# Experts' weights cast to bf16 through DRAM and loaded by SyncE, and four buffers of gathered rows, in a conv and mixture-of-experts step on 8 cores

## The chip, the cores and the metric

The kernel runs on the 8 cores of one Trainium2 chip. Each core takes one prompt sequence of 2048 tokens and 16 sample sequences of 4 tokens, with its own copy of all weights in DRAM; the cores exchange nothing. The metric is the device time in microseconds of the slowest core.

## What is computed

One layer of a hybrid trunk, in float32 at the interfaces:

```python
h = rmsnorm(x) * (1 + sc1) + sh1                  # adaLN; sh, sc, gt from silu(c) @ w_ada
b_a, c_a, h_a, v_b, g_b, mg_a, mg_b = split(h @ w_in)
y_a = (b_a * dwconv3(c_a * h_a)) @ w_out_a
y_b = silu(layernorm(dwconv31(v_b * sigmoid(g_b)) + bias)) @ w_out_b
x = x + gt1 * ((sigmoid(mg_a) * y_a + sigmoid(mg_b) * y_b) @ w_o)
h2 = rmsnorm(x) * (1 + sc2) + sh2
# MoE: top-1 of 4 groups, top-2 of its 4 experts; 16 experts, hidden width 256
x = x + gt2 * sum_e combine[e] * ((silu(h2 @ w1[e]) * (h2 @ w3[e])) @ w2[e])
y = rmsnorm(x)
```

D is 1024, there are 2112 tokens per core. Each expert has three weight blocks of 128 x 2048 float32 (1 MB each), `w1_d`, `w3_d` and `w2_d` in DRAM.

## The kernel before

Tokens go in five passes of 448, 448, 448, 448 and 320 (`PASSES`, `LAST` is pass 4, which holds the sample tokens). Matmuls are in bf16.

Stage one projects for mixer B and pass 0 of mixer A. Then the **long convolution** (width 31) runs as 16 channel groups of matmuls (L482 to L494), fed by `remap_in`, SBUF-to-SBUF copies that SyncE (SP) issues in two rounds. Stage two is `short(P)` for passes 1 to 4: mixer A's projections, with one block of the `w_ada` matmuls (`mod(hb)`) after every second projection; each block is a cast load into one of four `ring` buffers. Stage three runs pass by pass (`gate`, `ya`, `yb`, `wo`), and `beside(P, s)` threads the second norm, the router and the ranking of the previous pass between its matmuls. In it, `x2_ev` writes x in `xb`, SP stores it to `x2s` in two halves (L1630), and `apply2` (VectorE, L1139) overwrites `xb` in place, so it waits for the store of its pass to land; for the sample pass it writes to another buffer and doesn't wait. `rows_out` turns the normed rows to token order: PE transposes, ScalarE copies to one of two `hrow`, SP stores to `h2rows` (L1609). `ids_out` scatters token numbers to `slotid` from GpSimd (POOL).

Stage four is the **loop over 16 experts**, each with a capacity of CAP = 416 slots. `ex_turn` (L649) transposes the gathered rows `xsb` to `hE`; `ex_hidden` (L661, L665) does w1 and w3; `ex_out` (L678) does w2; ScalarE and VectorE put half each of the result into one of two `yrow`, and SP stores it to `yslots` (L1645). PE's order is turn(ex+1), out(ex), hidden(ex+1). Then `gather`, `combine` and the last norm.

Loads that cast float32 to bf16 are all issued by POOL: `w_ada`, `w_in`, `w_out`, `w_o`, and the experts' weights, straight into SBUF, in five slots of three tiles `wA`, `wB`, `wC` (NWS = 5). SP issues the rest. Each of the two has one ring over the core's 16 DMA engines: q0 is POOL's, q1 SP's. Every engine runs its program in order, and `on.wait_ge(signal, tag)` holds the whole program of that engine. POOL's order in the loop is:

```python
load_slots(0); load_slots(1)
for ex in range(NE):
    if ex + 2 < NE:
        load_slots(ex + 2)                   # 4 indirect DMAs, after exT of ex
    if ex + NWS < NE:
        on.wait_ge(mm, ("y", ex, 3, 1))      # the last matmul of expert ex
        load_expert(ex + NWS)                # 3 casting DMAs, 512 KB each as bf16
```

Experts 0 to 2 are loaded by POOL once stage three has passed the gates of pass 3 and its x2 store has landed, 3 and 4 after the gates of pass 4.

## Time and profile before

| | us |
|---|---|
| median of 3 runs (1047.54 to 1109.14) | 1048.71 |
| the profiled execution | 1045.57 |
| its span, on its slowest core (core 6) | 1043.5 |
| spans of the eight cores | 1019.9 to 1043.5 |
| PE / DVE / ACT / POOL busy | 754.4 / 456.6 / 338.7 / 206.4 |
| loop over experts, first to last wC matmul | 680.5 to 945.4 |

The profile is of one execution on its slowest core; times in it are from the start of the span. PE is TensorE's matmuls, DVE is VectorE, ACT ScalarE, POOL GpSimd, SP SyncE. Bytes of a DMA are counted as it writes them, so a cast from float32 counts half of what it reads. DMA share is the mean busy share of the 16 DMA engines.

### The profile page before, as it was taken

Reading aid. Unit: us, or ns where it says so; the run is one execution under the profiler, and the core shown is the slowest. Engines: PE = TensorE matmul, PEld = TensorE weight load, DVE = VectorE, ACT = ScalarE, POOL = GpSimd, SP = SyncE. Lnnn points to the kernel's source line nnn. Section 1 sums busy time; section 2 is a strip of 40 time slices with the busy share of each in tenths; the row PEclk is TensorE's granted clock in tenths of the full one; section 3 lists DMA queues with packets and bytes.
Section 4 is the critical chain, followed back from the end, with each engine's and each line's share of the span. In section 5 each row is a group of like instructions: output and inputs, shape, how many; then the busy total and the mean of one; then the engine's idle time right before and its main releaser. Section 6 shows DMA issues by size and latency. Waiting matters only on the chain.

```text
span 1043.5 us, 14536 instructions; the slowest of 8 cores (1019.9 to 1043.5 us)
## 1 busy us (share of the span) xinstructions
PE 754.4 (72%) x4975; PEld 430.8 (41%) x4982; DVE 456.6 (44%) x1029; ACT 338.7 (32%) x557; POOL 206.4 (20%) x253
## 2 busy tenths in 40 slices
PE   0488899979799999899888822486285585792652
PEld 0233454445464545354354512254153343451541
DVE  1346436463134474553645534144052333341666
ACT  1467325643122435334345151022021121221331
POOL 2300000201200002020021302542242242303730
PEclk9998999989899999999899855598697788896666
DMA  9999210599990107229038994378998997754685
GB/s 183 208 251 145 62 23 1 84 197 208 191 196 1 71 1 102 76 41 136 1 42 167 149 105 111 100 160 195 237 184 174 170 177 159 156 171 120 188 302 227
DMA packets 52977, 142.69 MB, mean 137 GB/s; under 512 B 16898, under 2 KB 27010, under 8 KB 49698
## 3 DMA queue, kind: packets, MB, share of 16 engines
q0 software_dynamic: 26752, 74.29, 40.9%
q1 hardware_dynamic: 26146, 67.40, 24.3%
q8 instruction: 43, 0.70, 0.3%
q14 instruction: 36, 0.29, 0.1%
HBM read 153.74 MB, written 36.42 MB: 182 GB/s over the span
## 4 chain that ended last, share of the span: by engine, by line
PE 41%; DMA 34%; DVE 9%; issue 6%; POOL 5%; ACT 3%; DVEq 0%; SPq 0%; another core or an unknown queue 0%; ACTq 0%; POOLq 0%
PE ps_all L409 17%; DMA xsb<-h2rows,idt 14%; DMA x2s<-xb 6%; PE ps_all L678 4%; DMA ring<-w_ada 4%; DMA early<-w_ada 3%; DMA h2rows<-hrow 3%; PE ps_all L494 3%; POOL xsb L1522 2%; PE ps_all L649 2%; DVE xb L1139 2%; PE ps_all L624 2%; PE ps_all L608 2%; PE ps_all L598 2%; PE ps_all L701 1%
## 5 line engine op out<-in xcount | busy, mean ns | idle before, releaser
L409 PE MATMUL ps_all<-hT,w1b 128*128 128x448 bf16 (+1 forms) x800 | 159.4, 360 | 15.4 <-ACT hT L736 11.4
L409 PE MATMUL ps_all<-hT,wg 128*128 128x448 bf16 (+1 forms) x640 | 127.6, 354 | 4.9 <-ACT sig L828 4.9
L649 PE MATMUL ps_all<-identB,xsb 104*128 104x104 bf16 x512 | 40.1, 247 | 108.0 <-DMA xsb<-h2rows,idt 99.4
L409 PEld LDWEIGHTS ps_all<-hT,w1b 128*128 128x128 bf16 x800 | 80.4, 102 | 86.8 <-issue 30.0
L1497 POOL DMA_INDIRECT slotid<-tok,six x38 | 36.6, 963 | 297.3 <-DVE six L1261 135.8
L917 ACT ACTIVATE yrow<-ps_all 104x512 bf16<-104x512 f32 x64 | 38.2, 597 | 160.5 <-PE ps_all L678 160.5
L409 PEld LDWEIGHTS ps_all<-hT,wg 128*128 128x128 bf16 x640 | 64.0, 102 | 59.4 <-issue 10.2
L649 PEld LDWEIGHTS ps_all<-identB,xsb 104*128 104x128 bf16 x512 | 34.4, 118 | 115.7 <-issue 113.3
L1522 POOL DMA_INDIRECT xsb<-h2rows,idt x64 | 70.3, 1099 | 42.9 <-issue 24.5
L1361 DVE COPY hE<-ps_all 128x832 bf16<-128x832 bf16 x64 | 36.3, 587 | 96.8 <-PE ps_all L649 95.2
L828 ACT ACTIVATE sig<-ps_all 128x448 bf16<-128x448 f32 (+1 forms) x80 | 40.9, 518 | 110.0 <-PE ps_all L409 98.3
L624 PE MATMUL ps_all<-merged,wo 128*128 128x448 bf16 (+1 forms) x320 | 60.5, 350 | 13.8 <-ACT hrow L856 12.2
L678 PE MATMUL ps_all<-wC,aT 128*104 128x512 bf16 x256 | 64.4, 409 | 0.8 <-DVE aT L1368 0.8
L1383 DVE CAST yrow<-ps_all 104x512 bf16<-104x512 f32 x64 | 44.2, 691 | 20.2 <-PE ps_all L678 20.2
L661 PE MATMUL ps_all<-hE,wA 128*128 128x416 bf16 x256 | 51.6, 345 | 0.9 <-DVE hE L1361 0.9
L665 PE MATMUL ps_all<-hE,wB 128*128 128x416 bf16 x256 | 51.1, 343 | 0.0
L1368 DVE TENSOR_TENSOR aT<-ps_all,slb 128x416 bf16<-128x416 f32 x32 | 18.9, 592 | 72.6 <-PE ps_all L665 72.6
L1544 POOL DMA_INDIRECT gat<-yslots,six x38 | 39.7, 1044 | 50.6 <-DMA yslots<-yrow 39.3
L624 PEld LDWEIGHTS ps_all<-merged,wo 128*128 128x128 bf16 x320 | 31.5, 100 | 41.1 <-issue 15.5
L1107 DVE TENSOR_TENSOR mtmp<-ps_all,sig 128x448 f32<-128x448 f32 (+1 forms) x40 | 23.8, 596 | 54.7 <-PE ps_all L598 49.4
L701 PE MATMUL ps_all<-dgA,gat 112*128 112x112 bf16 x224 | 22.0, 279 | 33.2 <-DMA gat<-yslots,six 27.1
L678 PEld LDWEIGHTS ps_all<-wC,aT 128*104 128x104 bf16 x256 | 34.2, 139 | 25.0 <-issue 7.4
(215 smaller groups left out, 1143.0 us busy)
## 6 DMA issues: line engine op xcount, KB each, us to landing
yslots<-yrow SPq DMA_DIRECT2D x16, 832.0 KB
ring<-w_ada POOLq DMA_DIRECT2D x20, 512.0 KB, 12.4
wA<-w POOLq DMA_DIRECT2D x16, 512.0 KB, 12.0
wB<-w POOLq DMA_DIRECT2D x16, 512.0 KB, 16.5
wC<-w POOLq DMA_DIRECT2D x16, 512.0 KB, 22.0
xs<-xT SPq DMA_DIRECT2D x4, 1792.0 KB, 13.4
xb<-xT SPq DMA_DIRECT2D x4, 1792.0 KB, 17.1
x2s<-xb SPq DMA_DIRECT2D x8, 896.0 KB, 18.9
```

What stands on the lines that cost most here:

```text
L409: x = pe.matmul(PS(b, P.n), wt[:, kc, j * 128:(j + 1) * 128], hT[P.idx][:, kc, :], start=(kc == 0), stop=(kc == NDC - 1))
L624: x = pe.matmul(PS(b, P.n), wo[m // 2][:, kc, (m % 2) * 128:(m % 2 + 1) * 128], merged[:, kc, 0:P.n], start=(kc == 0), stop=(kc == NDC - 1))
L649: x = pe.transpose(pv[:, j * CAP + t * TP:j * CAP + (t + 1) * TP], xsb[s][:, t, (2 * q + j) * 128:(2 * q + j + 1) * 128], identB[0:TP, 0:TP])
L661: x = pe.matmul(PS(b1, CAP), wA[slot][:, kc, f * 128:(f + 1) * 128], hE[s][:, kc, :], start=(kc == 0), stop=(kc == NDC - 1))
L665: x = pe.matmul(PS(b3, CAP), wB[slot][:, kc, f * 128:(f + 1) * 128], hE[s][:, kc, :], start=(kc == 0), stop=(kc == NDC - 1))
L678: x = pe.matmul(ps_all[0:TP, b, :], aT_[s][:, f, t * TP:(t + 1) * TP], wC[slot][:, f, h * 512:(h + 1) * 512], start=(f == 0), stop=(f == 1))
L828: act.activation(out=dst, in_=PS(ring.bank["gate", P.idx, half, m], P.n), func=AF.Sigmoid).then_inc(*ad.mark(("gate", P.idx, half, m)))
L917: act.activation(out=yrow[ex % 2][:, t, 0:512], in_=ps_all[0:TP, ring.bank["y", ex, t, 0], :], func=AF.Copy).then_inc(*ad.mark(("y", ex, t)))
L1383: dve.tensor_copy(yrow[ex % 2][:, t, 512:1024], ps_all[0:TP, ring.bank["y", ex, t, 1], :]).then_inc(*vd.mark(("y", ex, t)))
L1497: pool.indirect_dma_start(out=idt_d[:, :], out_offset=bass.IndirectOffsetOnAxis(ap=six[k][0:rows, gt:gt + 1], axis=0), in_=tok[0:rows, gt: ...
L1522: pool.indirect_dma_start(out=xsb[ex % 2][:, t, :], out_offset=None, in_=rows_d[:, :], in_offset=bass.IndirectOffsetOnAxis(ap=idt[0:TP, ex ...
L1544: pool.indirect_dma_start(out=gat[i % 2][0:rows, ti, k, :], out_offset=None, in_=ys_d[:, :], in_offset=bass.IndirectOffsetOnAxis(ap=six[k] ...
```

## The change

Each expert's weights are first cast by POOL from DRAM to a bf16 copy in DRAM, `wx_d`. POOL issues experts 0 to 4 once `remap_in` has landed (beside the long convolution), 5 to 10 after `halo` of pass 3 (end of its issues for stage two), and 11 to 15 in stage three, after the third gate block of passes 1, 2 and 3. `load_expert` moves to SP and loads from `wx_d` without a cast, at the places in SP's order that the diff shows; it waits for the casts of its pair of experts. The gathered rows get four buffers instead of two; the two new ones lie where the norm's and router's tiles were, so the first gathers into them wait for the last pass's row transposes and merge. POOL's loop then holds only gathers.

```diff
+    wx_d = nc.dram_tensor("wexp", [3 * NE, 128, 2048], BF16).ap()
-        xsb = [al("xsb%d" % i, [TP, 4, 1024], BF16, off=aU + 8192 * i) for i in range(2)]
+        NXS = 4
+        xsb = [al("xsb%d" % i, [TP, 4, 1024], BF16, off=o_) for i, o_ in enumerate((aU, aU + 8192, aS, aS + 8192))]
+        CASTS = {1: (11, 13), 2: (13, 15), 3: (15, 16)}
...
+            def cast_expert(ex):
+                for k, w_ in enumerate((w1_d, w3_d, w2_d)):
+                    pool.dma_start(out=wx_d[3 * ex + k], in_=w_[ex]).then_inc(*landed("cast", ex // 2).mark(3 * (ex % 2) + k))
...
             halo(PASSES[0])
+            for g in range(4):
+                on.wait_ge(landed("remap_in", 1, g), 0)
+            for ex in range(5):
+                cast_expert(ex)
             on.wait_ge(mm, ("cvbs", 15))
             for hb in range(8, 12):
                 load_mod(hb)
...
             halo(PASSES[3])
+            for ex in range(5, 11):
+                cast_expert(ex)
...
             for P in PASSES[1:]:
-                if P.idx == LAST:
-                    on.wait_ge(mm, ("gate", 3, 1, 7))
-                    for h in range(2):
-                        on.wait_ge(landed("x2st", 3, h), 0)
-                    load_expert(0)
-                    load_expert(1)
-                    on.wait_ge(mm, ("ya", 3, 7))
-                    load_expert(2)
+                if P.idx < LAST:
+                    on.wait_ge(mm, ("gate", P.idx, 0, 2))
+                    for ex in range(*CASTS[P.idx]):
+                        cast_expert(ex)
                 ids_out(PASSES[P.idx - 1])
-            on.wait_ge(mm, ("gate", LAST, 1, 7))
-            load_expert(3)
-            load_expert(4)
             ids_out(PASSES[LAST])
...
-                on.wait_ge(mm, ("exT", ex - 2, 3) if ex >= 2 else ("yb", LAST, 7))
+                if ex >= NXS:
+                    on.wait_ge(mm, ("exT", ex - NXS, 3))
+                elif ex >= 2:
+                    on.wait_ge(mm, ("row", NTT - 1))
+                    on.wait_ge(vd, ("mg", LAST, 7))
+                else:
+                    on.wait_ge(mm, ("yb", LAST, 7))
...
+            for ex in range(NXS):
+                load_slots(ex)
             for ex in range(NE):
-                if ex + 2 < NE:
-                    load_slots(ex + 2)
-                if ex + NWS < NE:
-                    on.wait_ge(mm, ("y", ex, 3, 1))
-                    load_expert(ex + NWS)
+                if ex + NXS < NE:
+                    load_slots(ex + NXS)
```

SP's part:

```diff
+            def load_expert(ex):
+                slot = ex % NWS
+                done = landed("expert", slot)
+                on.wait_ge(landed("cast", ex // 2), 5)
+                for k, w_ in enumerate((wA[slot], wB[slot], wC[slot])):
+                    sp.dma_start(out=flat(w_), in_=wx_d[3 * ex + k]).then_inc(*done.mark(ex))
+
             for P in PASSES:
                 i = P.idx
+                if i == LAST:
+                    on.wait_ge(mm, ("gate", 3, 1, 7))
+                    load_expert(0)
+                    load_expert(1)
+                    on.wait_ge(mm, ("ya", 3, 7))
+                    load_expert(2)
                 if i:
                     rows_out(PASSES[i - 1])
+                if i == LAST:
+                    on.wait_ge(mm, ("gate", LAST, 1, 7))
+                    load_expert(3)
+                    load_expert(4)
...
                 sp.dma_start(out=ys_d[ex * CAP:(ex + 1) * CAP, :].rearrange("(p t) d -> p t d", t=4), in_=yrow[ex % 2][:]).then_inc(*landed("ys", ex % 2).mark(ex))
+                if ex + NWS < NE:
+                    on.wait_ge(mm, ("y", ex, 3, 1))
+                    load_expert(ex + NWS)
```

## Rows read from the trace of the kernel before

**Rows 1.** The page: the span in 40 slices of 26 us, and DRAM traffic.
```profile
PE   0488899979799999899888822486285585792652
DMA  9999210599990107229038994378998997754685
...
HBM read 153.74 MB, written 36.42 MB: 182 GB/s over the span
```

**Rows 2.** The chain that ended last, in the loop: start us, us, what.
```profile
684.68 0.60 POOL wA L1488
...
690.95 19.77 DMA xsb<-h2rows,idt
...
725.27 30.63 DMA xsb<-h2rows,idt
...
920.37 3.46 PE ps_all L678 x16
...
931.82 3.46 PE ps_all L678 x16
...
945.38 0.03 issue
```

**Rows 3.** The list of waits: who waited for whom, us, times, longest.
```profile
POOL wA L1488 <- PE ps_all L678: 130.4, 11, 25.3
...
PE ps_all L649 <- DMA xsb<-h2rows,idt: 99.4, 8, 23.3
...
DVE xb L1139 <- DMA x2s<-xb: 22.9, 3, 9.1
```

**Rows 4.** Busy time by windows: us, engines, granted clock, DMA share, GB/s.
```profile
152.00:192.00 40.00, 39.63 (x302) 19.98 (x307) 22.68 (x29) 19.77 (x30) 0.22 (x1) 1.00 0.02 3
...
208.00:263.00 55.00, 48.51 (x428) 27.86 (x426) 27.23 (x43) 23.88 (x56) 6.91 (x15) 0.94 1.01 197
...
590.00:615.00 25.00, 12.85 (x96) 8.25 (x93) 6.76 (x26) 8.46 (x11) 8.96 (x12) 0.76 1.01 74
...
684.70:905.00 220.30, 137.77 (x919) 85.15 (x918) 75.46 (x151) 38.69 (x68) 71.69 (x81) 0.82 0.92 188
...
920.00:931.50 11.50, 10.89 (x85) 6.72 (x83) 6.08 (x11) 3.42 (x6) 0.00 (x0) 1.00 0.54 182
```

**Rows 5.** DMA in four windows: 196:211, 566:590, 1014:1021 and 402:426 us.
```profile
DMA packets 661, 2.46 MB, mean 164 GB/s; under 512 B 64, under 2 KB 64, under 8 KB 659
...
DMA packets 1056, 3.88 MB, mean 162 GB/s; under 512 B 112, under 2 KB 112, under 8 KB 1054
...
GB/s 0 0 0 0 0 0 0 0 0 88 124 102 66 117 329 351 315 388 395 395 410 388 388 402 395 395 410 373 366 380 414 370 634 357 369 532 246 492 492 328
...
GB/s 219 151 157 126 48 99 143 24 72 0 0 24 0 0 0 48 263 96 119 167 263 239 287 287 191 143 72 24 84 84 155 263 263 370 430 442 398 323 167 143
...
q1 hardware_dynamic: 525, 3.81, 97.0%
```

**Rows 6.** Timeline of SP, POOL and PE about stage two: start, us, instruction [idle before].
```profile
154.52 0.60 SPq L1589 DMA_DIRECT2D uT<-ub  x1
...
193.69 2.33 POOL L1428 DMA_DIRECT2D ring<-w_ada  x4 [40.97 <-PE ps_all L482]
...
229.78 0.58 PE L388 MATMUL ps_all<-scT,ring 128*128 128x17 bf16 x16 [6.49 <-DMA ring<-w_ada]
```

**Rows 7.** Timeline: pass 1's x2s store on SP and its apply2 on DVE.
```profile
402.55 4.68 SPq L1630 DMA_DIRECT2D x2s<-xb  x2
...
426.03 1.28 DVE L1139 SCALAR_TENSOR_TENSOR xb<-xb,gsc,rb 128x448 f32<-128x448 f32 x2 [7.92 <-DMA x2s<-xb]
```

**Rows 8.** Timeline of SP, row stores of passes 2 and 3, and PE's wait.
```profile
529.46 13.07 SPq L1609 DMA_DIRECT2D h2rows<-hrow  x4
...
591.65 19.19 SPq L1609 DMA_DIRECT2D h2rows<-hrow  x4
...
PE ps_all L624 <- ACT hrow L856: 12.2, 3, 9.8
```

More of the change, by code:

```diff
@@ L640, in ex_turn @@
             def ex_turn(ex):
-                s = ex % 2
+                s = ex % NXS
                 on.wait_ge(landed("slots", s), ex)
@@ L1483, in gpsimd @@
             halo(PASSES[3])
-            def load_expert(ex):
-                slot = ex % NWS
-                done = landed("expert", slot)
-                pool.dma_start(out=flat(wA[slot]), in_=w1_d[ex]).then_inc(*done.mark(ex))
-                pool.dma_start(out=flat(wB[slot]), in_=w3_d[ex]).then_inc(*done.mark(ex))
-                pool.dma_start(out=flat(wC[slot]), in_=w2_d[ex]).then_inc(*done.mark(ex))
+            for ex in range(5, 11):
+                cast_expert(ex)
             def ids_out(P):
@@ L1519, in load_slots @@
                 on.wait_ge(landed("idt"), 0)
-                on.wait_ge(mm, ("exT", ex - 2, 3) if ex >= 2 else ("yb", LAST, 7))
+                if ex >= NXS:
[5 more added lines that the diff above has]
+                    on.wait_ge(mm, ("yb", LAST, 7))
                 for t in range(4):
-                    pool.indirect_dma_start(out=xsb[ex % 2][:, t, :], out_offset=None, in_=rows_d[:, :], in_offset=bass.IndirectOffsetOnAxis(ap=idt[0:TP, ex, t:t + 1], axis=0),
-                                            bounds_check=bound_t, oob_is_err=False).then_inc(*landed("slots", ex % 2).mark(ex))
-            load_slots(0)
-            load_slots(1)
+                    pool.indirect_dma_start(out=xsb[ex % NXS][:, t, :], out_offset=None, in_=rows_d[:, :], in_offset=bass.IndirectOffsetOnAxis(ap=idt[0:TP, ex, t:t + 1], axis=0),
+                                            bounds_check=bound_t, oob_is_err=False).then_inc(*landed("slots", ex % NXS).mark(ex))
+            for ex in range(NXS):
+                load_slots(ex)
             for ex in range(NE):
-                if ex + 2 < NE:
-                    load_slots(ex + 2)
-                if ex + NWS < NE:
-                    on.wait_ge(mm, ("y", ex, 3, 1))
-                    load_expert(ex + NWS)
+                if ex + NXS < NE:
+                    load_slots(ex + NXS)
             def gather(P):
```

## The prediction

> **What bounds the kernel now.** The profiled execution took 1045.6 us with a span of 1043.5 on its slowest core; the median of the three runs is 1048.7, so I add 3 us to sums made on the profile. I read the 40 slices first [rows 1]. They show three regimes: PE full and DMA full from about 190 to 310 us (stage two), PE full and DMA half idle from there to 560, and from 690 to 905 DMA at 8 or 9 tenths while PE falls to 4 to 8. The last one is the expert loop. The chain of waits [rows 2] shows its beat: every second expert the chain leaves PE, goes through three weight issues and four gather issues on POOL, and then stays 20 and 31 us (two of the six times are shown) on the transfer of gathered rows, xsb. The list of waits gives the same: PE waited 99.4 us for xsb in 8 waits, and POOL waited 130.4 us in `load_expert` for the wC matmuls to finish [rows 3]. So the gathers of expert ex+3 are issued only after `load_expert(ex+5)`, whose wait POOL holds, and then go out behind 1.5 MB of cast weights. One expert took 17.4 us on average: from the issue after expert 0 (684.68) to the end of expert 15 (945.38) are 260.7 us for 15 experts. [...]
>
> **Loop: weights and gathers.** The change takes out 33 POOL issues (11 experts by 3, near 0.6 us each) and their wait, gathers four experts ahead, and halves what a weight load reads. Per expert, DRAM traffic goes from 3.15 (float32 weights) + 0.85 (gather) + 0.85 (yslots store) = 4.85 MB to 1.57 + 0.85 + 0.85 = 3.27 MB. At the 322 to 325 GB/s that casting windows read (worked out below) that is 10 us, under 11.45. A gather is now issued some 45 us before its use; the longest landing in the chain is 30.6 us [rows 2]. POOL needs 4 gathers by about 1.4 us, 5.7 us per expert. So PE sets the pace: 15 x 11.45 = 171.8 us instead of 260.7, **-88.9 us**. Slips: around experts 2 to 4 two x2b loads (1.83 MB each) also run; then 3 x 3.27 + 3.67 = 13.5 MB in 34 us is 394 GB/s, more than 325 gives, a backlog of some 2.4 MB or 7 us on SP's ring, where the yslots stores stand behind weights. yrow has two buffers, so a store has about 19 us to land, from its issue until the evictions of the second expert after it; most of the 7 us fits in that. Bounds 0 to 15; I take **+4**. The SP wait on y(ex,3,1) in `load_expert` stands right behind the store of the same expert, whose evictions need the same matmuls, so nothing new waits there. SP's wait for a cast costs nothing if the casts are done by 560; see below.
>
> **The price of a DRAM-to-DRAM cast.** The trace has none. Its nearest row is a cast into SBUF: with that alone, 2.46 MB moved in 15 us and 3.88 MB in 24 us, 162 and 164 GB/s as bf16 [rows 5]. One expert (1.57 MB) costs 9.6 us by it. But what a cast reads is twice that, 325 GB/s, while SP's plain transfers run at 390 to 410 GB/s in the same trace [rows 5]. If an engine's own pace were the limit, I would expect casts near 400 of read; that both casting windows stop at about 325 speaks for a limit in memory traffic. A DRAM-to-DRAM cast moves 3.15 MB in and 1.57 MB out, 4.72 MB: 14.5 us per expert at 325. So 9.6 us if only the engine's read counts, 14.5 us if writes count in the same limit. I take 14.5, since the casts' own rows look more like a limit on traffic than on the engines; both ends stay for the range.
>
> [...]
>
> **Casts beside the long convolution.** POOL's added wait is for remap_in. SP issues its last part of that at 154.5, so casts begin near 156.6; DMA is idle then (share 0.02, 3 GB/s from 152 to 192) [rows 4, 6]. Cover lasts until 193.7, when POOL issues load_mod(8) to (11) and five gate loads, as soon as the convolution's matmuls are done [rows 6]. Cover is 37 us. Five casts need 5 x 14.5 = 72.5 us (48 at the low price), so 35 us (11) of casts are still on POOL's ring, ahead of those loads. From 208 to 263 DMA share is 1.01 and PE waits for ring (6.5 us at 229.8) [rows 4, 6]: this stage is bound by exactly this ring, so the backlog is paid in full, first by mod 8, which PE takes at 207. Part is absorbed: zb<-zT moves SBUF to SBUF at 210 to 245 and does not need DRAM; about 5 us. **+30 us** (low end +7, and if a mixed stream is much slower, over 100, a rival below). Issuing 15 casts takes POOL 15 x 0.55 = 8 us, inside the 37.
>
> **Casts of experts 5 to 15.** POOL issues six casts after halo(3) (284 before), behind all of stage two's loads, and five more at the third gate block of passes 1, 2 and 3 (about 353, 418, 480). Stage two's loads drain in slice 11, by 313 [rows 1]; 11 x 14.5 = 160 us, plus 14 MB of x, x2s and row traffic (43 us), end at about 516, shifted by the 30. The stage runs to 650 and no expert is loaded before 548; so the casts fit, and the cast waits on SP are free. From 313 to 540 the slices show DMA mostly at 0 to 4 tenths, so this space is real [rows 1]. But the x2s stores meet the casts. apply2 on DVE waits for them: at 426.03 it had waited 7.9 us for the store issued from 402.55 on [rows 7], and behind DVE's wait stand the evictions of the ya and yb banks, which PE needs. DVE waited so in 3 passes, 22.9 us in all [rows 3]. With casts on the other ring a store of 1.83 MB takes about 15 us by 325 GB/s (16 packets of 7 KB per engine, each alternating with a cast's 12 KB of traffic) and the x load ahead of it 10. Pass 0's store just lands in time; pass 1's comes 8 to 14 us later than now, pass 2's about 5, pass 3's not at all (no casts are left). Bounds 0 to 30, taken **+12**. ids_out stands behind casts on POOL and its ring; idt is read only at 653, so nothing waits.
>
> **End of stage three.** Before, POOL's casts of experts 0 to 4, 7.9 MB and 48 us of ring time, ran in the last 90 us of this stage. Four row stores then took SP 19.2 us instead of 13.1 a pass earlier, and PE waited 12.2 us for hrow from 540 to 650, clock 0.76 [rows 4, 8]. Now SP issues experts 0 to 2 right behind the x2s store of pass 3, near 548: 1.83 + 4.7 MB at 325 is 20 us, gone by 570, before the rows of 592. Experts 3 and 4 (3.1 MB, 10 us) go out behind those row stores and ahead of pass 4's x2s store, for which nothing in the stage waits (apply2 for the sample pass does not wait for it). PE's wait may go whole, or stay for the part that the row stores take without weights beside them, as at 529 [rows 8]. Gain 2 to 16, **-8 us**.
>
> **Sum.** -88.9 + 4 + 30 + 12 - 8 = -51. 1045.6 - 51 = 994.7, plus 3 for the median: 997. DRAM traffic rises from 190 MB to 240 MB (25 MB written and read again) [rows 1], all of it ahead of the loop. I say **996 us**.
>
> **Rivals.**
> A, writes are free: the engine's read is the limit and a DRAM-to-DRAM cast costs 9.6 us. For it: the engines' share is already 1.01 at 197 GB/s, where casts fill the ring [rows 4]. Then +7 for the convolution and +5 for the stores: -88.9 + 4 + 7 + 5 - 8 = -81, 968 us. Chance 0.26.
> B, the loop stays with DMA: same 16 engines, which were busy 0.92 of it [rows 4], and only the casts' share falls. If small packets and the three streams hold each other up to 14 us per expert for the 11 experts that still load, the loop gains 61 instead of 89: 1026 us. Against it: at 920, with gathers gone and stores going, share is 0.54 at the full pace [rows 4], and the buffers give 45 us of lead. Chance 0.10. [...]
> C, slower than before: mixed reads and writes to DRAM are far slower than reads. From 402 to 426 x loads and x2s stores had SP's ring at 97% and moved only 160 GB/s [rows 5]. At that pace a cast (4.72 MB) takes 29 us, five take 147 with 37 covered, +110, more than the loop gives: -88.9 + 4 + 110 + 20 - 8 = +37, 1086 us. It decides from about 22 us per expert (5 x 22 - 37 = 73, what is left of the gain). Against it: within that same window the slices of 0.6 us run from 0 to 442 GB/s, so only a stretch of it is slow. Chance 0.07.
> D, the change does not reach the path (gathers still wait for something else and the loop stays at two beats): 1048.7 + 30 + 12 - 8 = 1083 by the costs alone. PE's list names xsb and nothing else, so 0.02; it counts as slower.
> My forecast and its near neighbours, 0.55.
>
> **Range.** The forecast's own range follows from its bounds: stores 0 to 30, slips 0 to 15, stage end -2 to -16, cast 13 to 16 us: 975 to 1020. A's is 955 to 980. To leave out no more than 0.2, the range takes A in and most of B: **954 to 1024**. About 2% (21 us) is what the timing can tell from no change. Faster by over 2% (below 1028; half of B counts): 0.86; within: 0.05; slower (C, D): 0.09.
>
> **What would show it.** The clean sign of the loop: wC matmul groups 11.5 us apart from expert 1 on, PE's waits for xsb gone, loop under 185 us, its clock at 1.00. The cast price: time from about 157 until the last of 15 casts lands, 72 us against 48 (A) or 147 (C); and PE's wait for ring near 208, 30 against 7. The stores: DVE's waits at `apply2` in pass 1, 8 before. Stage end: PE's wait for hrow. It would be wrong most likely by the cast's price, five times over in the one place where nothing hides it.

## The result, and the profile after

| | us |
|---|---|
| kernel with the change, median of 4 runs (1094.39 to 1104.15) | 1097.91 |
| kernel before, median of 4 runs (1040.97 to 1109.14) | 1048.12 |
| ratio | 1.050, 95% interval 1.045 to 1.055 |
| predicted | 996, range 954 to 1024 |

The change makes the kernel 5% slower, where I had forecast 5% faster. Ratios here and below, and times given from two runs, leave out runs in which some cores ran at a lower clock; the other times are medians of all runs.

From each core's trace I took the times at which PE reaches five landmarks: the first gate matmul of passes 0 to 4 (each starts that pass's share of stage three), the first wC matmul, the last one, and the end. One core's figures wander by several us, so each number is the median over the eight cores of the profiled execution:

| | before | after | predicted change |
|---|---|---|---|
| start to gates of pass 0 | 302 | 332 | +30 |
| gates of pass 0 to 1 | 50 | 50 | 0 |
| gates of pass 1 to 2 | 61 | **117** | stores, +12 in all |
| 2 to 3, 3 to 4 | 61, 62 | 62, 64 | |
| gates of pass 4 to first wC | 134 | 132 | -8 |
| loop, first to last wC | 257 | 205 | -85 |
| end | 102 | 104 | 0 |
| span | 1031 | 1072 | -51 |

The loop did get shorter by 52 us, and 87 us were lost ahead of it, 56 of them in one place. Medians do not add up exactly (their changes sum to +37, the spans differ by 41), and the slowest core lies further out than before (1095.8 against 1072; before 1043.5 against 1031), hence the 50 us of the timing.

The page of the kernel after, slowest core, is now of core 0. Its lines are the span, PE and DMA in 40 slices of 27.4 us, the two rings, the DRAM traffic and the casts (KB each, median us from issue to landing).
```profile
span 1095.8 us, 14613 instructions; the slowest of 8 cores (1042.4 to 1095.8 us)
...
PE   0587899545989970298989987414696489992552
...
DMA  9997329999999999804958193705699879645485
...
q0 software_dynamic: 21376, 74.29, 44.4%
q1 hardware_dynamic: 33058, 92.57, 29.0%
...
HBM read 178.90 MB, written 61.59 MB: 219 GB/s over the span
...
wexp<-w POOLq DMA_DIRECT2D x48, 512.0 KB, 47.3
```
Against [rows 1], PE has two new holes. Counted from 0 they are slices 7 to 9 (5, 4 and 5 tenths, 192 to 274 us) and slices 15 and 16 (0 and 2 tenths, 411 to 466 us). In the loop, slices 28 to 35, one hole is left, of 6 and 4 tenths at 822 to 877. Traffic is 240 MB, as counted.

The packets of q0 are the line to dwell on. That ring moved 74.29 MB before too (the casts write as many bytes to DRAM as they wrote to SBUF), but in 26,752 packets. Now there are 5,376 fewer, and 5,376 / 48 = 112 = 128 - 16. The packets in the two traces have these sizes: q0 sent 17,696 of 4,096 bytes before, and 11,552 of 4,096 and 768 of 32,768 bytes after. So the 48 casts of 512 KB, which took 6,144 packets of 4 KB into SBUF (128 each), took 768 packets of 32 KB into DRAM (16 each). Both source and destination of these are contiguous; `e1_rows` below breaks up the destination.

The list of waits, kernel after (us in total, times, longest), the whole span:
```profile
DVE xb L1142 <- DMA x2s<-xb: 67.8, 3, 46.9
...
PE ps_all L391 <- DMA ring<-w_ada: 66.0, 8, 26.3
...
PE ps_all L412 <- ACT sig L831: 41.5, 2, 39.8
...
ACT yrow L920 <- DMA yslots<-yrow: 31.2, 2, 22.9
...
PE ps_all L681 <- ACT yrow L920: 18.4, 1, 18.4
```
The first line was 22.9, 3, 9.1 [rows 3]. PE's 39.8 us for the gate banks (`sig`, which ScalarE empties) is the same hole seen from PE: DVE stands at `apply2`, ScalarE at `xb`, behind it. Of PE's waits for xsb, 99.4 us in 8 [rows 3], one is left, the first, before the loop; ScalarE's wait for yrow's store is new.

**First hole, the casts beside the convolution.** POOL's timeline (start, us, instruction, idle before), then windows (us; PE, PEld, DVE, ACT, POOL busy; granted clock, DMA share, GB/s).
```profile
157.56 7.45 POOL L1435 DMA_DIRECT2D wexp<-w  x15 [2.99 <-DMA uT<-ub]
195.55 2.33 POOL L1431 DMA_DIRECT2D ring<-w_ada  x4 [30.55 <-PE ps_all L485]
```
```profile
160.00:192.00 32.00, 32.00 (x245) 15.82 (x243) 18.76 (x23) 15.81 (x24) 5.01 (x11) 1.00 1.03 116
195.00:236.00 41.00, 13.36 (x101) 6.60 (x100) 11.63 (x22) 10.33 (x16) 4.97 (x9) 0.67 0.93 111
...
779.00:987.00 208.00, 170.45 (x1184) 102.15 (x1182) 97.04 (x189) 53.50 (x94) 47.12 (x44) 0.93 0.78 217
890.00:942.00 52.00, 47.04 (x342) 28.82 (x339) 29.59 (x61) 15.88 (x28) 17.13 (x16) 1.00 0.92 264
```
From 160 to 192 us only casts run:
```profile
DMA packets 211, 3.71 MB, mean 116 GB/s; under 512 B 96, under 2 KB 96, under 8 KB 96
...
q0 software_dynamic: 208, 3.67, 102.7%
```
Of the 208 packets 96 are of 4 bytes, the other 112 of 32,768 bytes, 4.68 us each on the average. The casts write 116 GB/s; with the twofold read that is 348 GB/s. The convolution runs on undisturbed (PE 32.00 of 32.00). Then `mod(8)`'s load, issued at 195.55, lands only 39.72 us later; PE is busy 13.36 of 41 us, at a granted clock of 0.67. In the chain:
```profile
195.55 39.72 DMA ring<-w_ada
...
394.20 47.13 another core or an unknown queue
...
820.37 38.73 DMA yslots<-yrow
859.24 0.60 ACT yrow L920
...
926.39 3.46 PE ps_all L681 x16
...
938.48 3.46 PE ps_all L681 x16
```

**Second hole, the store of x2.** The chain says "another core or an unknown queue" for 47.13 us at 394.20. The name is no help, but the timelines of SP and of DVE over the same time give it:
```profile
377.64 6.02 SPq L1649 DMA_DIRECT2D x2s<-xb  x2
```
```profile
441.43 1.28 DVE L1142 SCALAR_TENSOR_TENSOR xb<-xb,gsc,rb 128x448 f32<-128x448 f32 x2 [46.90 <-DMA x2s<-xb]
```
and the view of the tile x2s has its slowest landing:
```profile
DMA to landing us min/median/max: 7.0/14.4/78.3
```
The two halves of this store took 3.5 us each in the kernel before, and the longest of any pass there 26.2. What the rings did meanwhile, 390 to 440 us:
```profile
DMA packets 570, 6.97 MB, mean 139 GB/s; under 512 B 174, under 2 KB 174, under 8 KB 362
...
q0 software_dynamic: 286, 4.69, 85.7%
q1 hardware_dynamic: 283, 2.27, 14.6%
```
The rings sent equally many packets, 286 and 283, but POOL's held the engines 85.7% of the time and SP's 14.6%. Of the 286, 143 are data (4.69 MB / 32,768) and the other 143 are of 4 bytes. So a cast's packet lasted 50 x 16 x 0.857 / 143 = 4.8 us. SP's x2s packets of 7,168 bytes took 0.28 us each (188 of them in this window), and still its ring sent no more packets than POOL's. A half pass of x2s is 128 packets of 7,168 bytes and the x load 128 of 14,336, that is 8 per engine for each of the three; two halves and the x load ahead of them are 24, and 24 packets at 283 / 16 / 50 = 0.35 per us take 68 us. The two halves landed after about 64 and 78.

**The loop.** Its clock rose from 0.82 [rows 4] to 0.93 (the window from 779 above), and PE stops less. In [rows 2] two expert outputs lie 11.45 us apart; the lines 926.39 and 938.48 above are 12.1 apart, and the one long stop is a store of yslots, 38.7 us to land. Both are taken up below.

### The profile page after: what moved, and what is told of

It reads as the page before. It is cut to its first block, busy times and chain, and to the rows that moved or that the text cites. A ratio compares the mean times of both kernels' runs of the same rounds, so it can differ in the third digit from the quotient of the medians.

```text
span 1095.8 us, 14613 instructions; the slowest of 8 cores (1042.4 to 1095.8 us)
## 1 busy us (share of the span) xinstructions
PE 751.8 (69%) x4982; PEld 422.7 (39%) x4982; DVE 452.8 (41%) x1029; ACT 338.8 (31%) x557; POOL 200.3 (18%) x253
## 3 DMA queue, kind: packets, MB, share of 16 engines
q0 software_dynamic: 21376, 74.29, 44.4%
## 4 chain that ended last, share of the span: by engine, by line
PE 48%; DMA 21%; DVE 9%; issue 8%; another core or an unknown queue 7%; ACT 2%; POOL 2%; SPq 1%; DVEq 0%; ACTq 0%; POOLq 0%
PE ps_all L412 17%; DMA ring<-w_ada 8%; PE ps_all L627 6%; PE ps_all L681 4%; DMA yslots<-yrow 4%; DMA w1b<-w_in 4%; PE ps_all L664 3%; PE ps_all L497 3%; PE ps_all L668 3%; PE ps_all L601 2%; PE ps_all L611 2%; DVE xb L1142 2%; DMA x2s<-xb 2%; PE ps_all L652 1%
## 5 line engine op out<-in xcount | busy, mean ns | idle before, releaser
L412 PE MATMUL ps_all<-hT,w1b 128*128 128x448 bf16 (+1 forms) x800 | 162.6, 366 | 16.7 <-ACT hT L739 6.8
L412 PE MATMUL ps_all<-hT,wg 128*128 128x448 bf16 (+1 forms) x640 | 123.8, 347 | 41.5 <-ACT sig L831 41.5
L1527 POOL DMA_INDIRECT xsb<-h2rows,idt x64 | 68.6, 1072 | 130.6 <-PE ps_all L681 95.8
L627 PE MATMUL ps_all<-merged,wo 128*128 128x448 bf16 (+1 forms) x320 | 68.3, 371 | 16.3 <-issue 13.3
L652 PE MATMUL ps_all<-identB,xsb 104*128 104x104 bf16 x512 | 33.2, 216 | 51.8 <-DMA xsb<-h2rows,idt 27.5
L391 PE MATMUL ps_all<-scT,ring 128*128 128x17 bf16 x320 | 11.2, 172 | 66.0 <-DMA ring<-w_ada 66.0
L1142 DVE SCALAR_TENSOR_TENSOR xb<-xb,gsc,rb 128x448 f32<-128x448 f32 (+1 forms) x40 | 24.7, 639 | 72.2 <-DMA x2s<-xb 67.8
L1546 POOL DMA_INDIRECT gat<-yslots,six x38 | 38.9, 1024 | 84.3 <-DMA yslots<-yrow 61.5
L848 ACT ACTIVATE xb<-xb,modT_sb 128x448 f32<-128x448 f32 (+1 forms) x40 | 24.6, 632 | 83.7 <-DVE xb L1142 83.6
L652 PEld LDWEIGHTS ps_all<-identB,xsb 104*128 104x128 bf16 x512 | 28.0, 101 | 58.3 <-issue 54.5
## 6 DMA issues: line engine op xcount, KB each, us to landing
xs<-xT SPq DMA_DIRECT2D x4, 1792.0 KB, 13.6
```

What stands on the lines that cost most here:

```text
L412: x = pe.matmul(PS(b, P.n), wt[:, kc, j * 128:(j + 1) * 128], hT[P.idx][:, kc, :], start=(kc == 0), stop=(kc == NDC - 1))
L627: x = pe.matmul(PS(b, P.n), wo[m // 2][:, kc, (m % 2) * 128:(m % 2 + 1) * 128], merged[:, kc, 0:P.n], start=(kc == 0), stop=(kc == NDC - 1))
L652: x = pe.transpose(pv[:, j * CAP + t * TP:j * CAP + (t + 1) * TP], xsb[s][:, t, (2 * q + j) * 128:(2 * q + j + 1) * 128], identB[0:TP, 0:TP])
L1142: dve.scalar_tensor_tensor(xh(P)[:, dc, 0:npr], xb[1 - i % 2][:, dc, 0:npr], gsc2[:, dc, 0:1], rb[:, 0:npr], ALU.mult, ALU.mult).then_inc( ...
L1527: pool.indirect_dma_start(out=xsb[ex % NXS][:, t, :], out_offset=None, in_=rows_d[:, :], in_offset=bass.IndirectOffsetOnAxis(ap=idt[0:TP, ...
L1546: pool.indirect_dma_start(out=gat[i % 2][0:rows, ti, k, :], out_offset=None, in_=ys_d[:, :], in_offset=bass.IndirectOffsetOnAxis(ap=six[k] ...
```

## The experiments

Stretches are those of the table above, medians over the eight cores of one profiled execution each; a time of the kernel before beside a run is from its runs on the same chip. The runs stand on several chips, and the chips differ: the kernel before took 1048 us on the first, 1053 beside experiments 1 to 4, 1063 beside 5 to 8, and 1067 beside 9 and 10. Its stretches are known from the first chip. `e7_probe_copy` gives them for the chip of 5 to 8 as well, since it is the kernel before with copies added ahead of the gates of pass 0: from there on 50, 63, 64, 67, 140, 262 and 105. So a difference of a few us between stretches from two chips shows nothing by itself.

**1. The same casts in packets of 4 KB (`e1_rows`).** The rows of the bf16 copy lie 2176 apart, so nothing is contiguous beyond one row.
```diff
-    wx_d = nc.dram_tensor("wexp", [3 * NE, 128, 2048], BF16).ap()
+    wx_d = nc.dram_tensor("wexp", [3 * NE, 128, 2176], BF16).ap()
...
-                    pool.dma_start(out=wx_d[3 * ex + k], in_=w_[ex]).then_inc(*landed("cast", ex // 2).mark(3 * (ex % 2) + k))
+                    pool.dma_start(out=wx_d[3 * ex + k][:, 0:2048], in_=w_[ex]).then_inc(*landed("cast", ex // 2).mark(3 * (ex % 2) + k))
...
-                    sp.dma_start(out=flat(w_), in_=wx_d[3 * ex + k]).then_inc(*done.mark(ex))
+                    sp.dma_start(out=flat(w_), in_=wx_d[3 * ex + k][:, 0:2048]).then_inc(*done.mark(ex))
```

 With 4 KB packets the store of pass 0 lands in about 20 us: VectorE's longest wait for x2s falls from 47 to under 12 us, the stage of pass 1 (gates to output projection) from 108 to some 55, the time by 40 to 60 us, to 1040 to 1058. Theory T (traffic): the store is slow because casts fill DRAM's bandwidth, whatever their packets; then wait and time stay, 1090 to 1105. On the price of a cast: the same 14 us per expert if traffic limits (mod 8's load lands near 235 as in the changed kernel), 9.6 us if only 4 KB packets count (near 215).

Measured: 1071.9 (two runs, 1064.9 and 1079.0) against 1052.3, no interval; I had expected 1040 to 1058. The gates of pass 1 to 2 fell from 117 to 67, those of 2 to 3 rose from 62 to 92; the start stayed at 334, the loop at 207. DMA of `e1_rows` in the window 160 to 192 us (core 7):
```profile
DMA packets 1075, 3.94 MB, mean 123 GB/s; under 512 B 120, under 2 KB 120, under 8 KB 1072
...
q0 software_dynamic: 1072, 3.90, 103.2%
```
and its chain:
```profile
193.43 35.02 DMA ring<-w_ada
...
441.38 40.88 DMA x2s<-xb
```
Casts took 952 packets of 4,096 bytes in that window. So the packet's size does not change what a cast costs (123 GB/s against 116), and it is the cause of 50 of the 56 us: nothing else differs but the row spacing that sets it. But a half of the next pass's store still took 40.9 us, 17.5 more than in the kernel before (23.39 in its chain). A casting ring beside the stores has a second price even in small packets. In that window, 441 to 482 us, x2s's 256 packets took 0.73 us each on the average, where they took 0.28 between the large ones. So there is more to it than taking turns, and its cause is open. DRAM's limit is not shown: the traffic of that window (2.22 MB of casts times three and 3.94 MB of SP's) is 259 GB/s, less than the 348 of casts alone, and from 463 to 471 us SP's ring held the engines at 100% for 0.92 MB, with 0.08 MB of POOL's beside it. SP's ring had such a slow stretch in the kernel before too, without any cast [rows 5].

**2. Fewer casts beside the convolution (`e2_conv2`).** On top of `e1_rows`, only two experts are cast there, and 2 to 10 after stage two.
```diff
-            for ex in range(5):
+            for ex in range(2):
                 cast_expert(ex)
...
-            for ex in range(5, 11):
+            for ex in range(2, 11):
                 cast_expert(ex)
```

> As e1_rows, but only two experts are cast beside the long convolution (they fit in its 37 us at 14 us each) and nine after the last halo copy. Theory: the 32 us by which stage two began late are the overrun of casts 3 to 5. They go to zero, and the gates of pass 0 start near 302 instead of 332. The three casts moved lie in stage three, where with small packets they cost 0 to 15 us. Time 15 to 32 us under e1_rows. Rival: stage two is late for another reason (issue on POOL, the wait for the copies in), then it stays at 332.

Measured: 1065.29, ratio to the kernel before 1.011 (1.005 to 1.018). The start is back at 305 (300 on cores 4 to 7 alone), so the 29 us there are those of three experts' casts. But gates 3 to 4 rose from 62 to 90 (91 on cores 4 to 7), with 2 to 3 still at 94: the backlog moves on to the next stage whose stores it meets. I had expected that move to cost 0 to 15 us, and it took back nearly all of the 29.

**3. Only the buffers (`e3_four_buffers`).** The kernel before, with NXS = 4 and gathers four ahead; casts stay in POOL's loop.
```diff
+        NXS = 4
-        xsb = [al("xsb%d" % i, [TP, 4, 1024], BF16, off=aU + 8192 * i) for i in range(2)]
+        xsb = [al("xsb%d" % i, [TP, 4, 1024], BF16, off=o_) for i, o_ in enumerate((aU, aU + 8192, aS, aS + 8192))]
```

> The kernel before with four buffers of gathered rows and nothing else: POOL still casts the weights into SBUF, each load after the gathers of the expert four ahead. If what bound the loop was the lateness of the gathers (two buffers), most of the gain comes from this part: the loop falls from 250 to 255 us (first to last w2 matmul) to 200 to 215, time 1000 to 1010. If the loop is bound by what the DMA engines must carry with float32 casts (9.6 us of ring time for weights, plus gathers and stores), it falls to 225 to 240, time 1025 to 1035.

Measured: 1055.7 (two runs, 1055.3 and 1056.0) against 1052.3, no interval. The loop takes 256, before 257; both of my theories had it shorter. Its waits in 690 to 950 us and a window (core 7):
```profile
POOL wA L1489 <- PE ps_all L679: 113.4, 11, 16.1
...
PE ps_all L650 <- DMA xsb<-h2rows,idt: 54.3, 8, 9.8
```
```profile
720.00:940.00 220.00, 158.11 (x989) 96.20 (x988) 83.98 (x163) 43.89 (x77) 55.01 (x63) 0.82 0.84 182
```
PE waits for xsb less (54.3 us against 99.4 in [rows 3]), and gains nothing, since time reappears at other waits; clock and GB/s are near those of [rows 4] (0.82 and 182 against 0.82 and 188), DMA share is 0.84 against 0.92. The wait named by the chain of the kernel before was a place where a transfer-bound loop shows, and not its cause.

**4. x2b loads later (`e4_x2b_late`).** On `e1_rows`, the first two reloads of x2 go out after experts 9 and 11 instead of 2 and 3.
```diff
-                if ex == 2:
+                if ex == 9:
...
-                elif ex == 3:
+                elif ex == 11:
                     load_x2(PASSES[1])
```

> As e1_rows, but the loads of x2s for the combine (1.83 MB each) are issued after experts 9 and 11 instead of 2 and 3. Theory: the step of 30 to 36 us in the loop of the changed kernel (experts 5 to 7) is a yslots store that stands on SP's ring behind these two loads and three experts' weights while both yrow buffers are full. It goes; all steps are 11.4 to 12.1 us, the loop falls by 18 to 25 us against e1_rows. Rival: weights alone (1.57 MB per expert, issued just ahead) hold the stores, then a step over 20 us stays.

Measured: 1068.54, ratio 1.016 (1.002 to 1.029). The loop takes 199 instead of 207. On its slowest core, 760 to 960 us:
```profile
ACT yrow L920 <- DMA yslots<-yrow: 18.8, 2, 12.0
```
The longest step between experts, median over the cores, is 21.4 us (27.1 in `e1_rows`). The loads are a part of the stop, some 8 us where I had expected 18 to 25, and not all of it.

**5. Experts 0 to 4 as before (`e5_direct04`).** On `e4_x2b_late`: POOL loads 0 to 4 straight into SBUF in the old places, so only eleven experts are cast.
```diff
-        CASTS = {1: (11, 13), 2: (13, 15), 3: (15, 16)}
+        CONV, AFTER, BF, CASTS = (5, 6), (7, 8, 9, 10, 11, 12), (5, 6, 7, 8, 9, 10, 11, 12, 13, 14, 15), {1: (13,), 2: (14,), 3: (15,)}
...
-            for ex in range(5):
+            for ex in CONV:
                 cast_expert(ex)
...
-            for ex in range(5, 11):
+            for ex in AFTER:
                 cast_expert(ex)
...
+                    load_direct(0)
+                    load_direct(1)
...
```

> As e4_x2b_late, but experts 0 to 4 are again cast straight into SBUF by POOL at the end of stage three, as in the kernel before, and only experts 5 to 15 go through DRAM: 5 and 6 beside the long convolution, 7 to 12 after the last halo copy, 13, 14 and 15 one each in passes 1, 2 and 3. Theory (traffic): each cast through DRAM costs 14.4 us of the DRAM traffic of a core wherever it stands, so five fewer give back up to 72 us of the 90 us by which the changed kernel reaches its expert loop late; stage two starts on time (pass 0's gates near 302), the stage costs 15 to 30 us for six casts beside pass 0's and pass 1's stores, the loop keeps its 195 to 205 us. Time 1010 to 1030. Rival: the stage's loss comes from any cast beside the x2s stores and hardly depends on how many; then 1045 to 1060.

Measured: 1037.61 against 1062.62, ratio 0.974 (0.966 to 0.982), above the 1010 to 1030 that I had expected. The start is 303, gates 2 to 3 are 86, the loop is 203. Casting experts 0 to 4 through DRAM cost much and bought little, since they are not loaded in the loop: `e6_pool_loads` below, which casts them on the same chip, starts at 338, and from the gates of pass 4 to the first wC it takes 136 where `e5_direct04` takes 143. Without them the change gains.

**6. Who issues the loads (`e6_pool_loads`).** On `e4_x2b_late`, the bf16 loads from expert 5 on are issued by POOL, behind its gathers.
```diff
+                if ex + NWS < NE:
+                    slot, done = (ex + NWS) % NWS, landed("expertp", (ex + NWS) % NWS)
+                    on.wait_ge(landed("cast", (ex + NWS) // 2), 5)
+                    on.wait_ge(mm, ("y", ex, 3, 1))
+                    for k, w_ in enumerate((wA[slot], wB[slot], wC[slot])):
+                        pool.dma_start(out=flat(w_), in_=wx_d[3 * (ex + NWS) + k][:, 0:2048]).then_inc(*done.mark(ex + NWS))
...
-                if ex + NWS < NE:
-                    on.wait_ge(mm, ("y", ex, 3, 1))
-                    load_expert(ex + NWS)
```

> As e4_x2b_late, but from expert 5 on the bf16 weights are loaded by POOL, behind the gathers of the expert four ahead, instead of by SP behind the yslots store. Theory (SP's ring holds the stores up): with only stores on SP's ring each lands in 5 to 8 us, ScalarE's and VectorE's waits for yslots go, no step of the loop is over 14 us, the loop falls from 190 to 206 us to 182 to 188 us, time by 8 to 15 us. Rival: the move to SP is what made the loop fast (POOL's waits are back); then POOL's gathers come late again and steps of 20 us stay, time the same or longer.

Measured: 1076.8 (two runs, 1072.2 and 1081.4) against 1062.62. The whole time scatters too much for a verdict, but the loop is clear: 204 us, with POOL's loads at their old place in front of the next gathers, against 199 in `e4_x2b_late` (on another chip) and 262 in the kernel before on this one. Neither the 182 to 188 that I had expected nor a return to the old length came. Its only transfer wait of that kind on PE, 740 to 960 us of core 1, was
```profile
PE ps_all L652 <- DMA xsb<-h2rows,idt: 4.3, 1, 4.3
```
so neither SP as the issuer nor a POOL without weight loads is what makes the loop short.

**7. Copies without a cast (`e7_probe_copy`).** The kernel before, plus 15 copies of 1 MB float32 from DRAM to DRAM where the casts would be. They are additional work, and nothing reads them.
```diff
+    pr_d = nc.dram_tensor("probe", [15, 128, 2176], F32).ap()
...
+            for g in range(4):
+                on.wait_ge(landed("remap_in", 1, g), 0)
+            for j in range(15):
+                pool.dma_start(out=pr_d[j][:, 0:2048], in_=(w1_d, w3_d, w2_d)[j % 3][j // 3]).then_inc(*landed("probe", j // 6).mark(j))
             on.wait_ge(mm, ("cvbs", 15))
```

> The kernel before, with 15 copies from DRAM to DRAM added beside the long convolution, where the change has its casts: float32 to float32, 1 MB each, row by row, their result unused. Each copy moves 1.05 MB through the engines and 2.1 MB through DRAM. Traffic theory (330 GB/s a core, reads and writes together): 6.4 us a copy, 95 us in all, 58 beyond the cover; the gates of pass 0 start near 355 instead of 302 and the time rises by 50 to 58 us. Engine theory (an engine reads or writes near 25 GB/s at once, 400 for 16): 2.6 us a copy, 39 us, no delay and no change of time.

Measured: one run, 1119.78 against 1062.62, +57; the gates of pass 0 start at 362. Its DMA from 165 to 195 us (core 2), and PE's wait for `w_ada` in 190 to 370:
```profile
DMA packets 630, 4.65 MB, mean 155 GB/s; under 512 B 64, under 2 KB 64, under 8 KB 64
...
q0 software_dynamic: 627, 4.61, 89.6%
```
```profile
PE ps_all L389 <- DMA ring<-w_ada: 78.9, 3, 57.1
```
Read once and written once, 155 GB/s are 310 of traffic; the 31.5 MB took 37 us under the convolution and 60 after it (362 against 302), 324 GB/s. If only reads counted, at the casting windows' 325 GB/s, they would have taken 48 us and cost 11. Rival A falls by an experiment that has no cast in it.

**8 and 9. Casts only where there is room (`e8_six_casts`, `e9_nine_casts`).** On `e5_direct04`: `e8_six_casts` casts every second expert from 5 on, the others load directly; `e9_nine_casts` casts 5 to 10, 12, 13 and 15, and its last three at the fifth gate block instead of the third.
```diff
-        CONV, AFTER, BF, CASTS = (5, 6), (7, 8, 9, 10, 11, 12), (5, 6, 7, 8, 9, 10, 11, 12, 13, 14, 15), {1: (13,), 2: (14,), 3: (15,)}
+        CONV, AFTER, BF, CASTS = (5, 7), (9, 11, 13, 15), (5, 7, 9, 11, 13, 15), {1: (), 2: (), 3: ()}
```
```diff
-        CONV, AFTER, BF, CASTS = (5, 6), (7, 8, 9, 10, 11, 12), (5, 6, 7, 8, 9, 10, 11, 12, 13, 14, 15), {1: (13,), 2: (14,), 3: (15,)}
+        CONV, AFTER, BF, CASTS = (5, 6), (7, 8, 9, 10), (5, 6, 7, 8, 9, 10, 12, 13, 15), {1: (12,), 2: (13,), 3: (15,)}
...
-                    on.wait_ge(mm, ("gate", P.idx, 0, 2))
+                    on.wait_ge(mm, ("gate", P.idx, 0, 4))
```

> As e5_direct04, but only six experts (5, 7, 9, 11, 13, 15) go through DRAM, 5 and 7 beside the long convolution and four after the last halo copy; the other ten are cast straight into SBUF by POOL, those of the loop behind the gathers. Traffic theory: four casts take 58 us from 306 on and are nearly gone when pass 0's store is wanted, so stage three costs 0 to 10 us; the loop carries float32 for every second expert and lands between 200 and 255, near 225 us. Time 1015 to 1035. If it beats e5_direct04, stage three's traffic is dearer than the loop's.

> Between e8_six_casts and e5_direct04: nine experts go through DRAM, 5 and 6 beside the long convolution, 7 to 10 after the last halo copy (58 us, gone by about 364), and 12, 13 and 15 one each at the fifth gate block of passes 1, 2 and 3, where the DMA engines of the kernel before stood at 0 to 4 tenths; 11 and 14 are cast straight into SBUF in the loop. Traffic theory: the stage pays only where casts meet an x2s store, so 0 to 12 us for three casts in such gaps (26 in e5_direct04), and the loop is 205 to 215 us. Ratio to the kernel before 0.955 to 0.97, better than both. Rival: any cast in stage three costs its full 14 us of time; then it lies between the two or no better than e8_six_casts (0.9705).

Measured: `e8_six_casts` 1032.45 against 1062.62, ratio 0.971 (0.963 to 0.978); `e9_nine_casts` 1018.82 against 1066.99, ratio **0.958 (0.953 to 0.963)**. Both are faster than the kernel before, as expected. In `e8_six_casts` the gates of passes 1 to 4 are 60, 64 and 64 apart and the loop is 229; in `e9_nine_casts` they are 63, 64 and 67 and the loop is 208. Windows of `e9_nine_casts`: the start of stage three, the stretch in which the store of pass 1 is due, and the loop (core 6):
```profile
306.00:364.00 58.00, 56.39 (x306) 29.12 (x304) 23.80 (x43) 14.84 (x24) 0.00 (x0) 1.00 1.00 145
406.00:471.00 65.00, 55.26 (x319) 28.28 (x317) 34.27 (x92) 27.57 (x41) 7.59 (x10) 0.95 0.42 94
696.00:915.00 219.00, 172.23 (x1184) 102.69 (x1182) 96.56 (x189) 52.81 (x93) 53.48 (x52) 0.92 0.80 210
```
For comparison, `e5_direct04`, with two more experts' casts in the ring behind stage two, in the corresponding stretch:
```profile
433.00:510.00 77.00, 61.58 (x327) 29.91 (x326) 33.82 (x91) 25.90 (x39) 9.45 (x11) 0.89 0.56 85
```
On these cores the four experts behind stage two in `e9_nine_casts` have landed at 386 us and the one of pass 1 at 397, and pass 1's store is issued at 424 (DMA share 0.42, clock 0.95). In `e5_direct04` the six are in until 425 and the casts of pass 1 behind them until 445; they meet the store, issued at 431, and it lands at 470 (0.56, 0.89). Two experts fewer (and the later place of the last three casts, which no run here separates) go with a loop 5 us longer, 21 us less in gates 2 to 3 and 4 less in 1 to 2; the two runs are of different chips, so only the 21 is clear.

**10. Two buffers with the short loads (`e10_two_buffers`).** `e5_direct04` with
```diff
-        NXS = 4
+        NXS = 2
```

> e5_direct04 with two buffers of gathered rows instead of four. Four buffers alone brought the loop of the kernel before nothing (256 us against 257, e3_four_buffers). Theory: it is the halved read of the weights that shortens the loop, and with it two buffers do nearly as well, since POOL now holds nothing but gathers: loop 203 to 212 us, ratio 0.97 to 0.98. Rival: the early gathers are what lets the loop profit from lighter weights; then the waits for xsb are back and the loop is 220 to 240, ratio 0.99 to 1.01.

Measured: 1041.74 against 1066.99, ratio 0.980 (0.974 to 0.987); `e5_direct04` had 0.974 (0.966 to 0.982) on another chip. Loop 211 against 203, as my theory had it. With `e3_four_buffers`: four buffers are worth nothing alone, and with short weight loads the runs show no more than these 8 us, which the change of chip may share.

## Why the prediction was wrong

It was wrong in sign, by 102 us. Against the sum of -51 the stages changed by +37, and the 88 us between are: stores 47, loop 33, stage end 6, end 2. With the measured 59 us for the stores (56 + 1 + 2) in place of 12, the sum would be -4: the stores took away the gain, and the loop made it a loss.

**Cast price, right.** 14.5 us per expert gave +30 for the start, and the start went from 302 to 332. Casts moved 348 GB/s of traffic here and 369 in `e1_rows`, by their window's bytes written, times three; over the whole 67 us (37 covered, 30 paid) five experts' 23.6 MB are 352 GB/s. Copies without a cast reach 310 (`e7_probe_copy`). Rival A would have given +7, rival C +110. The two prices of the prediction differed in whether writes count, and in these runs they did. The 13 us at the low end of the cast's bounds rests on no row; an expert's 4.72 MB take 13.6 us at the 348 GB/s and 12.8 at the 369.

**Stores beside the casts, the step that failed.** I wrote that a store is "16 packets of 7 KB per engine, each alternating with a cast's 12 KB of traffic", and that "pass 0's store just lands in time". The prediction showed no row for the alternation, but the kernel before has it, from 216 to 235 us, with casts into SBUF on q0 and SP's copies to zb on q1:
```profile
q0 software_dynamic: 864, 3.15, 90.0%
q1 hardware_dynamic: 862, 0.81, 15.5%
```
Equal numbers, unequal time, as the 286 and 283 packets after, at 85.7% and 14.6%; in `e1_rows`, whose cast packets are small, the rings sent 407 and 414 from 441 to 463 us. It is not so in every stretch (558 and 916 from 235 to 248 us before), and the views do not name the engine of a packet, so the turns are shown as sums over the 16. The 12 KB was the packet of a cast into SBUF, 4 KB written (595 packets of 4,096 bytes from 196 to 211 us) and twice that read, carried over to a destination where it does not hold: the contiguous DRAM-to-DRAM casts of the kernel after write 32 KB a packet (143 from 390 to 440 us), 96 KB of traffic, eight times as much, 4.8 us each. The store of pass 0 was the one that suffered, 78.3 us to land where it had taken 3.5, and the stage paid +56 where I had +12 for all. `e1_rows` shows that 50 of these are the packet size. It also shows that the +12 would have been too low with small packets: +6 in pass 1 and +31 in pass 2. That second price comes with the casts that are still in the ring when pass 1's store goes out: +3 or less in gates 2 to 3 with four experts behind stage two (`e8_six_casts`, `e9_nine_casts`), +24 with six and one more in the next pass (`e5_direct04`), +31 with six and two more (`e1_rows`). I had counted the ring's work as ended at 516 and called the slices of 0 to 4 tenths free space. They are free on the average, but two slices between them, at 391 and 470 us, stand at 7 and 9 tenths [rows 1], and those are the ones in which the stores of passes 1 and 2 go out. With packets of 32 KB in place of 4 KB, the working of the prediction gives 16 x 4.8 = 77 us for the store. That this is so near the 78 measured is luck in part: only every second cast packet in the ring was a large one, and the x load stood ahead of the store, 24 turns or 68 us by the count above.

**Loop, right in kind, mis-sized by 33.** PE's waits for xsb did vanish from it, but behind the first expert's output there are 201.5 us, not 172 + 4. The parts: the median core's loop was shorter before than core 6's, on which the sum was made (253 us behind the first expert's output against 260.7), 7 us. The pace of experts 2 to 11 is 12.1, not 11.45, 5 us: [rows 2]'s pair of outputs, whose distance the 11.45 is, lies after the time at which `dgA` and `dgB` are made. VectorE makes them between the `hE` copies of the experts before, and PE waits for that, in 779 to 990 us of the kernel after:
```profile
PE ps_all L652 <- DVE hE L1364: 14.5, 14, 1.2
```
The kernel before has steps of 12.1 us too, between its longer ones. A pace read at the end of a loop needs a look at what no longer runs there. The largest part is the stop around expert 6: two steps of 32.8 and 17.4 us on core 0, 26 over the pace, where I had 4. Part of it could be read before: the kernel before has one step of 30 to 35 us on every core, beside the same two x2b loads (issued at 720 and 733 us on core 6), which I had put down to the late gathers alone. The DMA view of the kernel after at 825 to 860 us:
```profile
DMA packets 1849, 8.20 MB, mean 234 GB/s; under 512 B 412, under 2 KB 412, under 8 KB 1524
```
Gathers, stores, loads of weights and of x2b together move 234 GB/s there with the engines busy, and 264 in the steady stretch at 890 (DMA share 0.92), not the 325 of plain weight casts. At that pace the 13.5 MB of the prediction take 58 us where three steps of 12.1 give 36, a backlog of 21 instead of 7. That it reaches the store because one SP ring holds both is argued and not shown: SP's own issues took 8 us each, and the store issued at 820 took 38.7 to land.
```profile
820.37 0.33 SPq L1664 DMA_DIRECT2D yslots<-yrow  x1
...
833.56 8.41 SPq L1627 DMA_DIRECT2D wB<-wexp  x1
842.02 8.74 SPq L1627 DMA_DIRECT2D wC<-wexp  x1
```
`e4_x2b_late` shows that the x2b loads carry 8 of it. The remaining steps of about 20 us, which also occur with the loads issued by POOL (`e6_pool_loads`), are open: no run here takes away one of the other streams. So the slip is the term of this part that was mis-sized, 26 us on core 0 where the sum had 4.

What made the loop shorter was named half right. It was the halved read of the weights, with at most 8 of the 52 us from the buffers (`e3_four_buffers`, `e10_two_buffers`) and none seen from the freed POOL (`e6_pool_loads`). A load that reads half as much also no longer casts, and no run separates the two.

**Stage end, mis-sized by 6.** The four row stores of pass 3 did get faster, and PE's wait for hrow is all but gone; SP's timeline and PE's waits from 633 to 779 us, kernel after:
```profile
679.24 12.23 SPq L1611 DMA_DIRECT2D h2rows<-hrow  x4
```
```profile
PE ps_all L652 <- DMA xsb<-h2rows,idt: 27.5, 1, 27.5
...
PE ps_all L627 <- ACT hrow L859: 1.3, 1, 1.3
```
That is 12.23 us against 19.19 [rows 8], and 1.3 against 10.1 of wait in the same stretch of the slowest core before. But the wait for the first gathered rows, at the end of the stretch, was 23.3 there and is 27.5 now, and the stretch as a whole gave 2 us, not 8. I had not looked at what comes after the wait that goes, which is what a stage's end needs. Why the first gather takes longer was not tested.

**The rivals.** One reading was loose, though no sum rests on it: from 690 to 905 us [rows 1] has DMA at 7 to 9 tenths and PE at 2 to 8. C's time is near what came out (1086 against 1098), but not by C: casts were no slower than 14.5 us, so its mechanism did not happen. What was missing is a rival about the streams' order rather than their amount: the same bytes, with the wrong ring served too little.

## What to carry to other kernels

A cast from DRAM to DRAM costs three bytes of traffic for each byte that it writes (116 GB/s written were 348 of traffic here); plan it against the DRAM rate of a casting window, and only for data whose later load is on the path. Where another ring's transfers have a due time, count its packets and ask how large a packet each of them waits behind: here x2s and the x load ahead of it were 24 per engine, beside as many of the casting ring, of which every second took 4.8 us, and the halves landed after 64 and 78 us. Keep long background copies from being contiguous on both sides (gates 1 to 2 went from 117 to 67 us without that in `e1_rows`), and stop them before the first due store (gates 2 to 3: 86 us in `e5_direct04`, 64 and 64 in `e8_six_casts` and `e9_nine_casts`). A stage whose DMA share is low on the average can still have no room at its due times, as here with 0 to 4 tenths and two slices of 7 and 9.
